# One PSUM bank in place of two for the filler products of the attention stage, with the pool products moved into the score loop

### Which function is being tuned?

```python
def gqa_axial(p_att, q_norm, k_norm):            # 8 query heads, 2 key heads, head 64, 256 tokens
    ...
    def block(qb):
        s = jnp.einsum('bkgqd,bksd->bkgqs', qb, k_t).astype(jnp.float32)
        pr = jax.nn.softmax(s, axis=-1).astype(dt)
        return jnp.einsum('bkgqs,bksd->bkgqd', pr, v_t)
    ...

def multiscale_pool(z, pool_w, pool_scale):
    ...
    pooled = jnp.stack(outs, axis=2)
    y = jnp.einsum('bsgc,gcd->bsgd', pooled, pool_w.astype(jnp.float32)).reshape(B, S, POOL_W)
    return (y * pool_scale.astype(jnp.float32)).astype(z.dtype)
```

### Which lines change?

Filler groups that alternated between banks 6 and 7 all use bank 7, so each waits until the one before has been emptied. Bank 6 takes the transposes of the values, which move from the head of the stage to just before the score loop, and the four pool products, which used banks 0 to 3 ahead of the loop and now run in turns 0, 2, 4 and 6 of it, each once ScalarE has emptied the one before. On VectorE the filler portion that followed the scaling of the probabilities is split: its first half now comes between the row maximum and the scaling.

```diff
--- before.py
+++ after.py
@@ -150,11 +150,6 @@
     return share(n, KD - 2, 8 * PER_VECTOR - KF) if n < KD - 2 else 0
 
 
-def fill_bank(i):
-
-    return 6 if i > 10 + N_EARLY and i % 2 else 7
-
-
 def tiles(ap, n):
     return ap.rearrange("p (a b) -> p a b", b=n)
 
@@ -228,8 +223,8 @@
           "gate1": 76, "scaled_mix2": 77, "mix2": 86, "ffn2": 94, "out": 102}
 ZEROED = {"pad": 1, "stage": 3, "pool_in": 4, "scan": 6, "inverse": 8, "keys": 12, "pool": 14, "experts": 15}
 QK_V = {"sq": 0, "var": 5, "normed": 9, "rotated": 9, "roped": 15, "keys": 16}
-QK_PE = {"v": 0, "sum": 1, "rot": 4, "half": 9}
-QK_A = {"v": 1, "rsqrt": 2}
+QK_PE = {"sum": 0, "rot": 3, "half": 8, "v": 9}
+QK_A = {"rsqrt": 1, "v": 2}
 FIRST_A = {"tanh_c": 1, "ln_lambda": 2}
 FIRST_V = {"silu": 1, "decay_consts": 2}
 REL = {"sum": 1, "row": 2}
@@ -874,29 +869,24 @@
         for i, (name, n) in enumerate(tab):
             if i == 0:
                 e.wait_ge(s.mod, MODS)
-            elif i <= 10 + N_EARLY:
+            else:
                 e.wait_ge(s.fill_out, i)
-            else:
-                e.wait_ge(s.fill_out, i - 1)
-                e.wait_ge(s.qk_a, QK_A["v"])
-            out = B[fill_bank(i)][:, 0:T]
             for k in range(KD):
                 w = feed.tile(name, k, n)
                 if k < KD - 1:
-                    fed(out, w, hT[:, k, :], k == 0, False)
+                    fed(B[7][:, 0:T], w, hT[:, k, :], k == 0, False)
                 else:
-                    mm(out, w, hT[:, k, :], False, True).then_inc(s.fill_sum, 1)
+                    mm(B[7][:, 0:T], w, hT[:, k, :], False, True).then_inc(s.fill_sum, 1)
                 yield
 
     def background2():
         for br, src in enumerate((m.yaT, m.ybT)):
             for n in range(KD):
                 i = br * KD + n
-                if i < 2:
-                    e.wait_ge(s.fill_out, 33 + i)
+                if i == 0:
+                    e.wait_ge(s.fill_out, 34)
                 else:
-                    e.wait_ge(s.branch_out, i - 1)
-                out = B[fill_bank(34 + i)][:, 0:T]
+                    e.wait_ge(s.branch_out, i)
                 for k in range(KR):
                     if n == 0:
                         if br == 0:
@@ -905,9 +895,9 @@
                             e.wait_ge(s.yb, k + 1)
                     w = feed.tile(("w_branch_rwkv_2", "w_branch_pool_2")[br], k, n)
                     if k < KR - 1:
-                        fed(out, w, src[:, k * T:(k + 1) * T], k == 0, False)
+                        fed(B[7][:, 0:T], w, src[:, k * T:(k + 1) * T], k == 0, False)
                     else:
-                        mm(out, w, src[:, k * T:(k + 1) * T], False, True).then_inc(s.branch_sum, 1)
+                        mm(B[7][:, 0:T], w, src[:, k * T:(k + 1) * T], False, True).then_inc(s.branch_sum, 1)
                     yield
     fill = Filler(itertools.chain(background(), background2()), (10 + N_EARLY) * KD)
 
@@ -1124,10 +1114,6 @@
     e.wait_ge(s.col_out, COL_OUT["in2"] + 15)
     e.wait_ge(s.xf, KR)
     e.wait_ge(s.rwkv_out, KR)
-    e.wait_ge(s.bc_tok, KR)
-    for j in range(NT):
-        ins = flip(B[6][:, j * P:(j + 1) * P], m.att[:, 5, j * P:(j + 1) * P])
-    ins.then_inc(s.qk_pe, 1)
     for n in range(5):
         e.wait_ge(s.qk_v, QK_V["sq"] + n + 1)
         ins = mm(B[n // 2][:, n % 2 * T:(n % 2 + 1) * T], m.blk, m.asq[:, n * T:(n + 1) * T], True, True)
@@ -1141,17 +1127,17 @@
     fill(AT_NORM)
     e.wait_ge(s.qk_v, QK_V["roped"])
     mm(B[5][:, 0:T], m.col("half", 0, P), m.att[:, 4, :], True, True).then_inc(s.qk_pe, 1)
-    for g in range(4):
-        e.wait_ge(s.pooled, g + 1)
-        mm(B[g][:, 0:T], m.col("pool_w", g * P, P), m.pooled[:, g, :], True, True).then_inc(s.pool_sum, 1)
     fill(4)
+    e.wait_ge(s.bc_tok, KR)
+    for j in range(NT):
+        ins = flip(B[6][:, j * P:(j + 1) * P], m.att[:, 5, j * P:(j + 1) * P])
+    ins.then_inc(s.qk_pe, 1)
 
     def scores2(i):
         hd, j = items[i]
         if i >= 2:
             e.wait_ge(s.prob, n_items + i - 1)
         else:
-            e.wait_ge(s.yb, i + 1)
             e.wait_ge(s.qk_v, QK_V["keys"])
         mm(B[i % 2][:, 0:T], m.att[:, hd // 2, j * P:(j + 1) * P], m.kz[hd // 4][hd % 2], True, True).then_inc(s.score, 1)
 
@@ -1159,8 +1145,6 @@
         e.wait_ge(s.scaled, n_items + i + 1)
         if i >= 2:
             e.wait_ge(s.pT, n_items + i - 1)
-        else:
-            e.wait_ge(s.yb, i + 3)
         for kt in range(NT):
             ins = flip(B[2 + i % 2][:, kt * P:(kt + 1) * P], m.pbuf2[i % NBUF][:, kt * P:(kt + 1) * P])
         ins.then_inc(s.p_flip, 1)
@@ -1178,9 +1162,19 @@
                      kt == 0, kt == NT - 1)
         ins.then_inc(s.o_sum, 1)
 
+    def pool_product(g):
+        e.wait_ge(s.pooled, g + 1)
+        if g:
+            e.wait_ge(s.yb, g)
+        else:
+            e.wait_ge(s.qk_a, QK_A["v"])
+        mm(B[6][:, 0:T], m.col("pool_w", g * P, P), m.pooled[:, g, :], True, True).then_inc(s.pool_sum, 1)
+
     for i in range(n_items + 3):
         if i < n_items:
             scores2(i)
+            if i % 2 == 0 and i < 2 * KR:
+                pool_product(i // 2)
             fill(AT_SCORES)
         if 0 <= i - 2 < n_items:
             to_keys2(i - 2)
@@ -1498,7 +1492,7 @@
             for _ in range(KD - 1):
                 yield
             e.wait_ge(s.fill_sum, i + 1)
-            ps = B[fill_bank(i)][:, 0:T]
+            ps = B[7][:, 0:T]
             if i < 6:
                 act(m.att[:, i, :], ps, ACT.Copy).then_inc(s.fill_out, 1)
             elif i < 10:
@@ -1626,23 +1620,24 @@
 
 
     y, z = [m.arstd[:, j * 5 * T:(j + 1) * 5 * T] for j in range(2)]
-    e.wait_ge(s.qk_pe, QK_PE["v"] + 1)
-    act(m.vtok, B[6][:, 0:T], ACT.Copy).then_inc(s.qk_a, 1)
     e.wait_ge(s.qk_v, QK_V["var"] + 3)
     link(act(y, z, ACT.Ln))
     link.wait()
     act(y, y, ACT.Exp, scale=-0.5).then_inc(s.qk_a, 1)
     fill(2 * AT_NORM)
     fill(AT_NORM)
-    for g in range(4):
-        e.wait_ge(s.pool_sum, g + 1)
-        act(m.ybT[:, g * T:(g + 1) * T], B[g][:, 0:T], ACT.Copy, scale=m.col("pool_scale", g)).then_inc(s.yb, 1)
     fill(4)
+    e.wait_ge(s.qk_pe, QK_PE["v"] + 1)
+    act(m.vtok, B[6][:, 0:T], ACT.Copy).then_inc(s.qk_a, 1)
     for i in range(n_items + 3):
         if i < n_items:
             st = m.stat2[i % NBUF]
             e.wait_ge(s.row_max, n_items + i + 1)
             act(m.pbuf2[i % NBUF], B[i % 2][:, 0:T], ACT.Exp, bias=st[:, 0:1], accum_out=st[:, 1:2]).then_inc(s.prob, 1)
+            if i % 2 == 0 and i < 2 * KR:
+                g = i // 2
+                e.wait_ge(s.pool_sum, g + 1)
+                act(m.ybT[:, g * T:(g + 1) * T], B[6][:, 0:T], ACT.Copy, scale=m.col("pool_scale", g)).then_inc(s.yb, 1)
             fill(AT_SCORES)
         if 0 <= i - 2 < n_items:
             e.wait_ge(s.p_flip, n_items + i - 1)
@@ -2060,11 +2055,11 @@
                 for _ in range(KR - 1):
                     yield
                 e.wait_ge(s.branch_sum, i + 1)
-                gate, ps = m.gates[3 * n + br], B[fill_bank(34 + i)][:, 0:T]
+                gate = m.gates[3 * n + br]
                 if br == 0:
-                    stt(m.mg[:, n, :], gate, 1.0, ps, ALU.add, ALU.mult).then_inc(s.branch_out, 1)
+                    stt(m.mg[:, n, :], gate, 1.0, B[7][:, 0:T], ALU.add, ALU.mult).then_inc(s.branch_out, 1)
                 else:
-                    link(stt(m.part[n % 2], gate, 1.0, ps, ALU.add, ALU.mult))
+                    link(stt(m.part[n % 2], gate, 1.0, B[7][:, 0:T], ALU.add, ALU.mult))
                     link.wait()
                     tt(m.mg[:, n, :], m.mg[:, n, :], m.part[n % 2], ALU.add).then_inc(s.branch_out, 1)
                 yield
@@ -2293,13 +2288,14 @@
                 e.wait_ge(s.scaled, n_items + i + 1 - NBUF)
                 e.wait_ge(s.p_flip, n_items + i + 1 - NBUF)
             e.tensor_reduce(st[:, 0:1], B[i % 2][:, 0:T], AX, ALU.max, negate=True).then_inc(s.row_max, 1)
+            fill(AT_SCORES)
         if 0 <= i - 2 < n_items:
             pb, st = m.pbuf2[(i - 2) % NBUF], m.stat2[(i - 2) % NBUF]
             e.wait_ge(s.prob, n_items + i - 1)
             link(e.reciprocal(st[:, 2:3], st[:, 1:2]))
             link.wait()
             ts(pb, pb, st[:, 2:3], None, ALU.mult).then_inc(s.scaled, 1)
-        fill(AT_SCORES * (i < n_items) + AT_KEYS * (0 <= i - 2 < n_items))
+            fill(AT_KEYS)
         if 0 <= i - 3 < n_items:
             hd, j = items[i - 3]
             lo, at = 64 * (hd % 2), hd // 2 * T + j * P
```

### What did one profiled run look like?

How to read it: one execution, slowest core, us unless ns; L and a number is a source line. 1 busy time by engine, 2 the same in 40 slices (tenths; PEclk the granted TensorE clock), 3 DMA queues, 4 the chain that set the end, 5 groups by cost and what they waited for, 6 DMA issues and landing times.

```text
span 1712.2 us, 25592 instructions
## 1 busy us (share of the span) xinstructions
PE 1507.7 (88%) x11216; PEld 1146.6 (67%) x11216; DVE 555.4 (32%) x1229; ACT 269.9 (16%) x662; POOL 66.8 (4%) x96
## 2 busy tenths in 40 slices
PE   7999999999999999999887889999987667677665
PEld 3787888888788888888665777887854233233222
DVE  2464544444345111027747634324220000000001
ACT  2142100000331000002323323221010000000001
POOL 0040000000000000000111011200000000000000
PEclk8999999999999999999999999999998886877777
DMA  9745777876325444444100002323979999999996
GB/s 397 296 148 221 274 317 279 329 293 250 145 99 217 177 148 149 147 148 144 55 26 26 20 8 75 123 99 126 414 273 419 420 420 419 420 420 420 420 420 284
DMA packets 57774, 405.93 MB, mean 237 GB/s; under 512 B 6200, under 2 KB 8504, under 8 KB 9152
## 3 DMA queue, kind: packets, MB, share of 16 engines
q1 hardware_dynamic: 53120, 384.06, 57.0%
q10 hardware_dynamic: 4544, 20.24, 3.0%
HBM read 403.21 MB, written 1.06 MB: 236 GB/s over the span
## 4 chain that ended last, share of the span: by engine, by line
PE 68%; DMA 24%; DVE 5%; ACT 1%; issue 0%; SPq 0%; POOL 0%; ACTq 0%; DVEq 0%; POOLq 0%
PE bank L503 67%; DMA arena<-weights 13%; DMA weight_ring<-weights 5%; DMA normed_T<-weights 5%; DVE arena L1734 3%; PE bank L510 1%; DVE arena L1740 1%; ACT arena L1332 1%; DVE arena L1737 1%; DVE ies_modulation_rows_rstd L2187 0%; DMA arena<-x 0%; SPq L2515 0%; POOL arena L2424 0%; ACT L1332 0%; DVE arena L2129 0%
## 5 line engine op out<-in xcount | busy, mean ns | idle before, releaser
L503 PE MATMUL bank<-normed_T,weight_ring 128*128 128x256 f32 x2528 | 578.8, 384 | 8.0 <-ACT arena L1332 5.8
L503 PEld LDWEIGHTS bank<-normed_T,weight_ring 128*128 128x128 f32 x2528 | 473.7, 191 | 85.1 <-ACT arena L1332 11.6
L503 PE MATMUL bank<-arena 64*64 64x64 f32 (+7 forms) x5350 | 413.3, 350 | 108.4 <-DMA arena<-weights 71.9
L503 PEld LDWEIGHTS bank<-arena 64*64 64x64 f32 (+5 forms) x5350 | 263.2, 147 | 257.4 <-DMA arena<-weights 106.4
L503 PE MATMUL bank<-arena,weight_ring 128*128 128x256 f32 (+1 forms) x1568 | 351.4, 381 | 3.1 <-DVE arena L1740 3.1
L503 PEld LDWEIGHTS bank<-arena,weight_ring 128*128 128x128 f32 x1568 | 296.9, 191 | 44.1 <-issue 3.6
L1332 ACT ACTIVATE arena<-bank 128x256 f32<-128x256 f32 (+3 forms) x320 | 116.1, 370 | 1051.3 <-PE bank L503 709.4
L1740 DVE SCALAR_TENSOR_TENSOR arena<-arena,bank 128x256 f32<-128x256 f32 x137 | 57.7, 421 | 498.9 <-PE bank L503 253.0
L503 PE MATMUL bank<-weight_ring,arena 128*32 128x256 f32 (+1 forms) x896 | 81.2, 455 | 31.8 <-DMA weight_ring<-weights 28.7
L503 PEld LDWEIGHTS bank<-weight_ring,arena 128*32 128x32 f32 (+1 forms) x896 | 33.3, 127 | 73.9 <-DMA weight_ring<-weights 38.8
L1740 DVE SCALAR_TENSOR_TENSOR arena<-weight_ring,silu_c,arena 128x1024 f32<-128x1024 f32 x63 | 80.8, 1282 | 1.7 <-DVE arena L1740 0.4
(11 more groups left out here) (127 smaller groups left out, 544.7 us busy)
## 6 DMA issues: line engine op xcount, KB each, us to landing
weight_ring<-weights SPq DMA_DIRECT2D x240, 1024.0 KB, 6.6
arena<-weights SPq DMA_DIRECT2D x116, 1024.0 KB, 27.3
arena<-weights ACTq DMA_DIRECT2D x13, 1024.0 KB, 23.6
normed_T<-weights SPq DMA_DIRECT2D x8, 1024.0 KB, 28.9
arena<-packed ACTq DMA_DIRECT2D x1, 2720.0 KB
arena<-bias_by_distance ACTq DMA_DIRECT2D x2, 1024.0 KB, 16.7
arena<-x SPq DMA_DIRECT2D x1, 1024.0 KB, 5.0
normed_T<-weights ACTq DMA_DIRECT2D x1, 1024.0 KB, 4.8
```

Of the source, the lines that this page charges most:

```text
L503: return e.matmul(out, lhsT, rhs, start=start, stop=stop, skip_group_check=True)
```

### How long did it take before?

| | us |
|---|---|
| median of 3 runs | 1714.52 (1713.95 to 1715.9) |
| profiled execution | 1713.95 |
| its span | 1712.2 |
| TensorE busy | 1507.7 (88%) |
| VectorE busy | 555.4 (32%) |
| ScalarE busy | 269.9 (16%) |
| chain that ended last | PE 68%, DMA 24%, DVE 5%, ACT 1% |
| attention stage, in the profile's time | about 1072 to 1198 |

### What was expected?

The prediction took TensorE to set the pace between about 1072 and 1198 us. Its terms, 2.8, 5.3, 2.8 and perhaps 0.1 us, sum to 11.0 us of loss, giving 1725.5 us, range 1722 to 1728.5.

### Did it help?

Change in run time: +0.88%.

| | before | after |
|---|---|---|
| median, us | 1715.21 | 1730.97 |
| runs, us | 1713.95 to 1720.64 | 1730.02 to 1732.99 |
| span of the profiled execution, us | 1712.2 | 1728.1 |
| TensorE busy, us | 1507.7 | 1515.9 |

The medians are 15.8 us apart. The ratio is 1.0088, 95% interval 1.0063 to 1.0111, which is 10.8 to 19.0 us. The forecast was 1725.5 us, at most 1728.5. The interval of the loss still holds the forecast 11 us, so the whole times alone hardly tell by how much the forecast was off; the traces do. Later executions of the kernel before (18, median 1714.86 us) put the loss at 16.1 us.

The account below looks back on a forecast made before the run.

Parts of the forecast that it names:

- six handovers of gate groups ahead of the score loop: Eight gate groups run back to back ahead of the score loop; six exposed waits for the previous tanh, 6 x 0.47 = 2.8 us.
- transposes behind the filler multiply, turns 11 to 15: Score loop: VectorE's branch work before scaling delays transposes, 0.97 us in each of turns 11 to 14, 1.42 in 15: 5.3 us.
- three handovers of branch groups behind the loop: Behind the score loop, three handovers among four branch groups wait for multiply and add, 0.94 us each: 2.8 us.
- moved transposes and pool products: Moved value transposes and pool products cost what they did before; their waits add perhaps 0.1 us.
- Gates inside the score loop hidden: Inside the score loop, value and score products, 1.28 us with their overlap, hide the gates' handover.
- Handed on to the end: First expert weights are issued behind the branch sums, so transfers start later by the same time and the end moves along.
- transfer-bound expert stage: Strongest way to no loss: expert stage absorbs the delay, its loads starting as early as before; 1714.5 us, same 0.02.

### Why the prediction named the right waits and missed their size

The prediction said 1725.5 us, 1722 to 1728.5, with the main waits in their places; the kernel took 1730.97, 15.8 us over the kernel before instead of 11.0. The failed step is the price of a wait: idle time as printed was taken for what the wait costs. It also left out that ScalarE comes late to one of these waits.

The main cause of the loss is the single filler bank. Going from two banks to one lengthens the stretch from the last gate group beside the recurrence to the router's transposes by 12.35 us when VectorE scales the probabilities first (177.48 to 189.83), and by 9.10 us when it does the filler multiply first, as in the changed kernel (183.92 to 193.02). The second cause is this order of VectorE: put alone into the kernel before, the filler multiply ahead of the scaling costs 6.44 us (176.75 to 183.19). Put in when the moves are already there, with two banks, it costs 6.44 too (177.48 to 183.92). Together with the moves of the value transposes and pool products (0.73), 9.10 and 6.44 make 16.27 us, the whole difference of that stretch. With one bank already there the order adds just 3.19, for both make TensorE wait for the same multiply.

| part | forecast, us | measured, us |
|---|---|---|
| six handovers of gate groups ahead of the score loop | 2.8 | 5.37 |
| transposes behind the filler multiply, turns 11 to 15 | 5.3 | 6.44 |
| three handovers of branch groups behind the loop | 2.8 | 3.71 |
| moved transposes and pool products | 0.1 | 0.73 |
| sum | 11.0 | 16.25 |
| stretch as a whole | | 16.27 |

Point by point:

- Handovers of gate groups, mis-sized. A handover is the wait of TensorE until the bank it is to fill has been emptied. Its price was read as the 0.47 us printed ahead of a group that waits. Distances from start to start say 4.19 us for a group with a handover and 3.45 without: 0.74. The 3.7 us that the prediction gives a group either way is its length to the end of its last matmul, which in a stream overlaps the next group. The 0.27 us between 0.47 and 0.74 are the end of the last matmul, which has no successor to hide it (163 ns, by the modelled ends), and a longer first one (483 ns in place of 379). Five handovers cost 3.7 us. Both prices could be had from the trace before, from its two groups 4.19 us apart and its run of five in 17.26.
- One handover, mis-sized for another reason. It was counted like the others, but the tanh that empties the first group stands in ScalarE's program behind logarithm, table load and exponential, which end at about 1079.6 us while the group was summed at 1078.6. The next group starts 1080.02 - 1075.02 - 3.45 = 1.55 us late, and its longer first matmul adds 0.10. With two banks that delay cost nothing. All six handovers together, by starts: the first five groups took 1096.16 - 1075.02 = 21.14 us in place of 17.26, the rest 1108.45 - 1098.33 = 10.12 in place of 1103.19 - 1094.56 = 8.63, in all 5.37 us more.
- Transposes behind VectorE's filler multiply: right in place and in printed wait (0.98 and 1.44 us against 0.97 and 1.42), again too cheap, since the break in the stream was left out: a turn grew from 4.89 to 6.08 us.
- Handovers behind the loop: 0.97 us idle against 0.94 forecast, but 1205.56 - 1202.59 = 2.97 us from start to start against 1.73 of a branch group in the stream, so 1.24 each.
- The moves, put at 0.1 us, were small but more than that: with them alone the kernel took 1715.19 us against 1714.86 (ratio 0.9990 to 1.0012), and its stretch grew by 0.73. Of this the first pool product's wait until ScalarE has emptied bank 6 makes 0.43. The other 0.30 is a wait for bank 7, which the gate groups in the score loop still shared in that kernel; it belongs to the single bank.
- Gates inside the score loop hidden, right but for one: in turns 4 to 10 no wait stands; the group behind the fourth scores starts 0.2 us late and costs 0.30 in all.
- Handed on to the end, right: the low 71 GB/s ended near 1195 us and now near 1210, and what follows the router's transposes took 466.3 us before and 465.8 after. The transfer-bound expert stage absorbed nothing of it.

The accounts rest on the stretch, with one trace for each kernel; whole times scatter by some us. By whole times one bank against two costs 1729.56 - 1715.19 = 14.4 us when VectorE scales first, by the stretch 12.35. What follows the stretch took from 465.8 to 468.7 us in the profiled executions; why it varies was not looked into.

Not tried was to let the two halves of bank 7 serve in turn. ScalarE would then read one half while TensorE writes the other. The Trainium skill, page "PSUM — Partial Sum Buffer", section "PSUM bank collisions raise a hardware error", says that two engines must not be in the same bank and quadrant at once whichever columns they touch; no run here shows it.

### What carries over to other kernels?

Price a new wait in a matmul stream by the distance from start to start of a group with such a wait and of one without, not by the idle time printed: here 0.74 us against 0.47, at each of many waits. A second accumulation bank also covers the times when the engine that empties it is busy with something long, so read that engine's whole program around the handover: here one such time cost 1.65 us in place of 0.74. When two parts of a change make an engine wait for the same result, undo each alone and both: the single bank cost 9.10 us on top of VectorE's changed order, and that order 6.44 us with two banks but only 3.19 with one.

### What was not expected of the hardware?

A matmul record of 128x256 float32 stands in the trace with 379 ns and follows its predecessor after 216; behind a wait the first takes 483. So 0.27 us are lost at such a break of the stream besides the printed idle time, and about the same for a short break as for a long one: a turn with 0.29 us printed grew by 0.56, a branch group with 0.97 printed by 1.24. Where the first record behind the break is a 128x128 transpose, 0.22 us are lost: a turn with 0.98 us printed grew by 1.20.
